# A prompt unit's transposed weights ahead of the sample's mixing on TensorE

## The diff under test

In the loop of the three stages, `unit_t` of a turn is issued before `mix` of the same turn, where it was issued after it. The work itself, and the order on the other engines, is the same.

```diff
@@ attend_pe, the loop over the samples
                 turn(i + 1, 3)
             else:
                 ahead(0, 0, range(4, 8))
-            mix(i)
             if u is not None:
                 unit_t(u)
+            mix(i)
             if more:
                 scores(i + 1)
             else:
```

## What the kernel has to compute

```python
def mem_attention(xn, mem_k, mem_v, w_q, w_o):      # 4 heads of 256, 256 memory tokens
    q = (xn @ w_q).reshape(B, T, H_M, DH_M)
    s = jnp.einsum('bqhd,bmhd->bhqm', q, mem_k) * (DH_M ** -0.5)
    p = jax.nn.softmax(s, axis=-1)
    o = jnp.einsum('bhqm,bmhd->bqhd', p, mem_v)
    return o.reshape(B, T, D_MODEL) @ w_o

def diff_softmax_mix(q, k, v, mask, lam, scale):    # 8 heads, 2 maps each
    s = jnp.einsum('bqhmd,bkhmd->bhmqk', q, k) * scale
    s = jnp.where(mask, s, -jnp.inf)
    p = jax.nn.softmax(s, axis=-1)
    a = p[:, :, 0] - lam * p[:, :, 1]
    return jnp.einsum('bhqk,bkhe->bqhe', a, v)
```

## The kernel as it stood

| | |
|---|---|
| median of 3 runs | 1279.2 us (1279.09 to 1281.93) |
| the profiled execution | 1279.12 us, its span 1277.8 us |
| TensorE matmuls busy | 1200.2 us (94% of the span) |
| VectorE, ScalarE busy | 583.5 us (46%), 400.0 us (31%) |
| memory stage of layer 0, 320 to 382 us | TensorE 59.58 us busy, granted clock 1.00 |
| differential stage, 768 to 862 us | TensorE 86.99 us busy, granted clock 0.94 |
| memory stage of layer 1, 925 to 985 us | TensorE 58.37 us busy, granted clock 1.00 |

### Profiler output for the unedited kernel

How to read it: one execution, slowest core, us unless ns; L and a number is a source line. 1 busy time by engine, 2 the same in 40 slices (tenths; PEclk the granted TensorE clock), 3 DMA queues, 4 the chain that set the end, 5 groups by cost and what they waited for, 6 DMA issues and landing times.

```text
span 1277.8 us, 22921 instructions
## 1 busy us (share of the span) xinstructions
PE 1200.2 (94%) x9572; PEld 814.5 (64%) x9572; DVE 583.5 (46%) x1163; ACT 400.0 (31%) x739; POOL 146.7 (11%) x184
## 2 busy tenths in 40 slices
PE   6999999999999799999989999989999799999996
PEld 5866679877776555555447776766777466555443
DVE  3764368875545622212145666536554551222222
ACT  3532423263443111111135334455444311111113
POOL 5120013111001011001002230001000101101000
PEclk8999999999999899999999999989999999999999
DMA  9575354468659389999974477703875957999994
GB/s 302 150 235 132 99 167 142 139 224 309 227 193 403 136 338 421 420 421 421 421 291 132 138 260 246 264 1 100 297 274 199 356 192 319 420 420 420 420 420 196
DMA packets 112884, 340.65 MB, mean 267 GB/s; under 512 B 7470, under 2 KB 75386, under 8 KB 84096
## 3 DMA queue, kind: packets, MB, share of 16 engines
q1 hardware_dynamic: 107600, 323.51, 67.1%
q0 software_dynamic: 4736, 14.42, 3.7%
q10 hardware_dynamic: 432, 1.11, 0.3%
HBM read 328.48 MB, written 10.54 MB: 265 GB/s over the span
## 4 chain that ended last, share of the span: by engine, by line
PE 77%; DMA 8%; DVE 6%; ACT 5%; issue 2%; POOL 1%; SPq 0%; DVEq 0%; POOLq 0%; ACTq 0%
PE ps L2368 14%; PE ps L613 9%; PE ps L614 9%; PE ps L615 9%; DMA arena<-in_w_exp_up 8%; PE ps L2445 6%; PE ps L2414 4%; PE ps L1528 3%; PE ps L1542 2%; PE ps L1567 2%; DVE wl L607 2%; PE ps L1631 2%; PE ps L1613 2%; ACT wh L599 1%; PE ps L2345 1%
## 5 line engine op out<-in xcount | busy, mean ns | idle before, releaser
L2368 PE MATMUL ps<-arena,mkv 128*64 128x256 f32 x2048 | 229.5, 381 | 8.8 <-DMA arena<-in_w_exp_up 7.9
L2368 PEld LDWEIGHTS ps<-arena,mkv 128*64 128x64 f32 x2048 | 148.0, 137 | 97.3 <-issue 19.2
L613 PE MATMUL ps<-bx,wh 128*128 128x320 f16 (+2 forms) x688 | 193.4, 288 | 10.1 <-DVE wl L607 4.1
L614 PE MATMUL ps<-bx,wh 128*128 128x320 f16 (+2 forms) x688 | 193.4, 288 | 0.0
L615 PE MATMUL ps<-bx,wl 128*128 128x320 f16 (+2 forms) x688 | 193.2, 288 | 0.0
L607 DVE SCALAR_TENSOR_TENSOR wl<-stg,wh 128x1024 f16<-128x1024 f32 x122 | 154.5, 1306 | 50.1 <-ACT wh L599 50.1
L599 ACT ACTIVATE wh<-stg 128x1024 f16<-128x1024 f32 x122 | 122.3, 1050 | 148.0 <-PE ps L615 130.1
L2585 DVE TENSOR_TENSOR arena<-ps,arena 128x512 f16<-128x512 f32 x64 | 44.0, 688 | 151.1 <-ACT arena L2531 118.0
L613 PEld LDWEIGHTS ps<-bx,wh 128*128 128x128 f16 x688 | 69.1, 101 | 34.3 <-issue 14.4
L2589 DVE COPY arena<-ps 128x1 f32<-128x1 f32 x32 | 5.0, 158 | 187.2 <-PE ps L2392 187.2
L613 PE MATMUL ps<-arena,wh 128*128 128x320 f16 x288 | 87.2, 303 | 0.9 <-ACT mkv L1210 0.9
(11 more groups left out here) (438 smaller groups left out, 1781.6 us busy)
## 6 DMA issues: line engine op xcount, KB each, us to landing
arena<-in_w_exp_gate SPq DMA_DIRECT2D x64, 1024.0 KB, 15.5
arena<-in_w_exp_up SPq DMA_DIRECT2D x64, 1024.0 KB, 18.0
arena<-in_w_exp_down SPq DMA_DIRECT2D x32, 1024.0 KB, 15.2
stg<-in_w_exp_down SPq DMA_DIRECT2D x32, 1024.0 KB, 16.9
arena<-in_cache_mem_k SPq DMA_DIRECT2D x16, 1024.0 KB, 8.1
arena<-in_cache_mem_v SPq DMA_DIRECT2D x16, 1024.0 KB, 5.4
stg<-in_w_in_a SPq DMA_DIRECT2D x28, 512.0 KB, 4.7
stg<-in_w_qkv_c SPq DMA_DIRECT2D x20, 512.0 KB, 3.9
```

What stands on the lines that cost most here:

```text
L613: nc.tensor.matmul(out, wh[:, s, at:at + 128], hi, start=start, stop=False, **flags)
L614: nc.tensor.matmul(out, wh[:, s, at:at + 128], lo, start=False, stop=False, **flags)
L2368: last = nc.tensor.matmul(ps[64 * j:64 * j + 64, UB, 256 * m:256 * m + 256], xe[:, q % 2, j, k, :], gu[:, g % 2, j, m, k, :], start=(k == ...
```

## Measured

Change in run time: +0.98%.

With the change the kernel takes 1291.2 us (median of 4 runs, 1289.41 to 1293.19) where it took 1279.1: a ratio of 1.0098, 95% interval 1.0079 to 1.0116, which is 12 us slower. The change only swaps two groups of matmuls: in the profiled executions they are busy for 1200.6 us after it and 1200.2 us before, and the mean granted clock is 0.978 in both. The span grew from 1277.8 to 1290.9 us, by 13.1; TensorE's time without a matmul grew from 77.6 to 90.3 us (span less busy time), by 12.7. So what came in is idle time.

What follows compares the result with a forecast made beforehand. TensorE was taken to set the pace in all three attention stages. Waits of 8.6 + 3.0 us less 1.5 saved gave 10 us, less about 1 taken up: 1288.2 us, 8 times in 10 between 1284 and 1292.

Steps and rivals of the forecast that it cites:

- The new wait: Differential stage: TensorE must begin with the unit and stands idle about 1.15 us until VectorE ends the unit's factors.
- Its size, unit by unit: Differential units 0 to 5 lose 0.45, 1.07, 0.78, 0.78, 1.16, 1.17 us; 6 and 7 about 1.5, 1.7; memory units 0.45, first 0.1.
- Which stage pays: New waits cost 8.6 us in the differential stage and 1.5 us in each memory stage, 3.0 for both.
- The sum: All three attention stages: 8.6 + 3.0 - 1.5 = 10 us, nearly all at the end, less about 1 us.
- the two terms that it took off: 1.5 us saved on the mixing over 15 turns, and about 1 us taken up by waits for transfers.
- The saving: Mixing with scores behind: 0.1 us for each of 15 turns; 0.2 a turn, about 1276 us, if factors come in time.
- ScalarE's copies: Two copies now after the mixing, behind 0.9 us or more of scores, should just fit; last turn's copy laid bare.

## Afterwards

### Why the prediction was right

The change makes the kernel 12 us slower because TensorE now meets the wait for a unit's factors bare, in stages where TensorE sets the pace: its idle time grew by 12.7 us in the profiled executions. (A unit is the piece of the prompt's attention that shares a turn of the loop with a sample; its factors are the reciprocal sums that scale its softmax weights.) The prediction said 1288.2 us, slower for this reason; 1291.2 us was measured, inside its range of 1284 to 1292 but near the top.

**The new wait.** The step was: the unit's product, put first, must wait until VectorE has written the unit's factors, and the mixing no longer hides this. Right, and shown twice. In the trace the wait for the factors grows from 1.3 to 9.9 us in the differential stage and from nothing to 1.2 us in each memory stage. And when the product read the factors of the unit before, so that this wait fell away while its place stayed as changed, the kernel took 1280.95 us, and the old order with the same factors 1276.3: 4.7 us were left of the 12, and 2.0 of the 12.7 us of idle time. In the last turn of that kernel the exponentials themselves came late (2.40 us of idle time). With the last two turns put back in the old order it took 1274.2 us, some 2 us less than that old order throughout (the kernel before took 1278.6 us beside the one and 1278.4 beside the other).

**Its size, unit by unit.** The prediction took the distance from the start of the mixing to the end of the factors, less 0.1 us for a switch saved. For units 1 to 5 of the differential stage that is 0.97, 0.68, 0.68, 1.06 and 1.07 us; the turns grew by 0.94, 0.65, 0.63, 1.05 and 1.04. Unit 0, forecast at 0.35, added 1.1 us: its wait was 0.38 us, but the stretch of lower clock that both kernels have near the start of the stage (770 to 776 us before, 778 to 784 after) now fell on its product and its mixing. For a unit of a memory stage it forecast 0.35 us; the turn went from 7.50 to 7.83 us.

**Which stage pays.** 8.6 us were put on the differential stage and 3.0 on the two memory stages, before 1.5 were taken off. With the change in the memory stages alone the kernel lost 1.7 us (0.3 to 2.9), with it in the differential stage alone 14.6 us (12.4 to 16.7). The order was right, and 8.6 was too small for the differential stage. The two parts add to 16.3 us, more than the change; TensorE's idle time, 9.0 us more in the one and 2.5 in the other, adds up to nearly the whole change's 12.7.

**The sum.** TensorE's idle time in the three stages was forecast as 8.6 + 3.0 us. By the waits of the traces it grew by some 9 in the differential stage (8.6 at the units' product, 0.5 at the last turn's transposes, small terms both ways beside them) and by 2.4 in the memory stages: 11.5, as forecast. The 3 us that the forecast lacks are mostly in the two terms that it took off, 1.5 us of matmul time saved and 1 us taken up by later waits. The matmuls' busy time did not fall over the span (1200.2 before, 1200.6 after), and nothing was taken up: the delay was 13.0 us after the last memory stage and 13.1 us at the end of the span, and outside the three stages the idle time grew by about 1 us, for a reason that the runs leave open.

**Where the saved matmul time went: the clock, which the prediction left out.** In the last two turns of the differential stage the profiled execution lost 2.92 and 4.89 us where waits at full clock would give 1.4 and 1.9. Some 1.6 and 2.9 us of that are matmuls at half the clock: the granted clock was 0.50 around 849 us and from 862 to 866 us, and unit 7's product took 3.44 us instead of 1.83. About 3.0 us came back behind the stage, where the kernel before had its own low stretch, from 853 to 867 us. With the last two turns left in the old order the kernel took 1288.0 us, but its clock fell one turn earlier, at 833 us; so the fall is not bound to those two turns. A fall between 785 and 852 us stands in all three profiles (one for each kernel) that have the bare wait in the differential stage's turns (the change, its differential part alone, and the change without the last two turns), and in none of the five others. How much the clock takes, net of what comes back, can be estimated: matmuls ran for about 37 us at the lower clock over the whole span before and for about 40 after, and half of the difference, 1.5 us, is what full clock would have spared. That is what the forecast's saving was to bring, so the two cancel in the busy time. Why the clock falls behind these waits is not shown.

**The saving.** 0.1 us a turn was taken from the mixing that lost its switch (0.90 against 1.00 us), and the prediction noted 0.2 if no wait ate the rest. Where nothing was waited for, a turn shortened by 0.32 us, from 7.50 to 7.18. The Trainium skill, page TensorEngine Tiling (Array Packing), section Key Properties, says that a change of the tiling mode drains TensorE; the trace agrees as far as it goes: the old turn goes from products with 128 columns to 32 and back twice, the new one once, and the new one is shorter by these 0.32 us. The drain itself is not seen.

**ScalarE's copies.** They were expected to fit behind the mixing, except in the last turn. They did: only there TensorE waited for one, 0.5 us.

### What to carry to other kernels

Before two groups are swapped on the engine that sets the pace, read for each when its last input is ready: a group that stands in front of a late one is not only work, it is what hides the wait. Here a gain of 0.3 us a turn was bought with a wait of 0.4 to 3.3 us. With the wait for VectorE taken away by using another unit's factors, and the last two turns left in the old order, the kernel with the joined runs took 1274.2 us, against 1276.3 in the old order with the same factors and 1278.6 of the kernel before. This suggests to bring the late input forward first, and only then to join the runs; no run here does so with the unit's own factors.

### What the runs showed that was not expected

Waits of about a microsecond, one in each turn, go together with falls of TensorE's clock from 1.00 to 0.50 in the middle of a stage that is otherwise busy: one turn then took 13.93 us instead of 12.29 (unit 5, in the change without the last two turns, and in the full change) with the same wait, 1.12 and 1.11 us. The turn's matmuls are the same in number and shape. The page TensorE: Matmul & The Clock Gate of the Trainium skill, section What's actually happening, says that TensorE's clock depends on how busy it has been recently; the traces agree as far as they show falls in the middle of this stage only behind the bare waits, but the place of a fall differed between the profiled executions of the three kernels (833, 847 and 864 us; 847 and 861; 833). With one profile for each kernel, that the waits bring the falls is likely and not shown.
